# RWKV-7 state recurrence in a hybrid block: two precomputed 64x64 maps per chunk and head

**Profiler page.** One profiled execution on the slowest core, in us unless ns is written; L12 is line 12 of the kernel. 1 busy time (PEld: TensorE's weight loads), 2 busy tenths in 40 slices (PEclk: granted clock), 3 DMA queues, 4 the chain that ended last, 5 costly groups with the idle time before them and its releaser, 6 DMA issues.

```text
span 481.5 us, 10029 instructions; the slowest of 8 cores (466.9 to 481.5 us)
## 1 busy us (share of the span) xinstructions
PE 425.4 (88%) x4378; PEld 287.1 (60%) x4378; DVE 205.5 (43%) x330; ACT 183.5 (38%) x306; POOL 44.4 (9%) x93
## 2 busy tenths in 40 slices
PE   0999999999985769799999999999987949999773
PEld 0766777777454533487878767999964433444211
DVE  2966987468665594534223212244423160010003
ACT  3868888466437501700420212466520120120001
POOL 7101101101000001700000000022100000000000
PEclk9999999999989789969999958799986978999997
DMA  8956433080160278823553224920049999999970
GB/s 220 247 156 107 120 99 88 0 261 2 51 172 3 54 185 228 262 77 94 172 182 97 83 90 109 351 91 3 1 132 311 316 334 319 329 321 321 328 277 25
DMA packets 57084, 79.69 MB, mean 166 GB/s; under 512 B 3472, under 2 KB 25392, under 8 KB 57040
## 3 DMA queue, kind: packets, MB, share of 16 engines
q1 hardware_dynamic: 53072, 76.26, 52.1%
q10 hardware_dynamic: 3968, 2.79, 3.1%
HBM read 77.69 MB, written 1.05 MB: 164 GB/s over the span
## 4 chain that ended last, share of the span: by engine, by line
PE 73%; DMA 9%; ACT 8%; DVE 7%; issue 2%; ACTq 0%; SPq 0%; DVEq 0%
PE PS L510 20%; PE PS L473 17%; PE PS L693 8%; DMA panel<-w_down 6%; PE PS L525 5%; PE PS L834 3%; PE PS L845 3%; PE PS L781 2%; ACT diag L1027 2%; DMA xs<-xT 2%; PE PS L817 1%; PE PS L821 1%; PE PS L599 1%; PE PS L861 1%; PE PS L862 1%
## 5 line engine op out<-in xcount | busy, mean ns | idle before, releaser
L473 PE MATMUL PS<-r1h,whi 128*128 128x512 f32 x136 | 55.7, 410 | 13.3 <-DVE wlo L1252 13.3
L905 ACT ACTIVATE ytmp<-PS 128x512 f32<-128x512 f32 (+2 forms) x25 | 14.6, 583 | 121.4 <-PE PS L510 118.4
L473 PE MATMUL PS<-r1h,wlo 128*128 128x512 f32 x136 | 53.6, 394 | 0.0
L473 PE MATMUL PS<-r1l,whi 128*128 128x512 f32 x136 | 53.5, 393 | 0.0
L510 PE MATMUL PS<-ring,hown 128*64 128x128 f32 (+3 forms) x252 | 48.5, 422 | 4.1 <-DMA ring<-w_in 4.1
L473 PEld LDWEIGHTS PS<-r1h,whi 128*128 128x128 f32 x136 | 25.9, 190 | 27.8 <-DVE wlo L1252 12.9
L510 PE MATMUL PS<-panel,f 128*64 128x512 f32 x128 | 29.9, 600 | 6.5 <-DMA panel<-w_down 6.5
L510 PE MATMUL PS<-panel,hf 128*64 128x512 f32 x128 | 31.4, 639 | 1.7 <-issue 1.7
L525 PEld LDWEIGHTS PS<-fold,ytmp 128*128 128x128 f32 x176 | 24.4, 216 | 14.2 <-issue 9.7
L510 PEld LDWEIGHTS PS<-ring,hown 128*64 128x64 f32 (+1 forms) x252 | 17.8, 140 | 22.7 <-issue 18.4
L525 PE MATMUL PS<-fold,ytmp 128*128 128x64 f32 x176 | 27.3, 307 | 3.0 <-ACT ytmp L905 3.0
(11 more groups left out here) (238 smaller groups left out, 718.5 us busy)
## 6 DMA issues: line engine op xcount, KB each, us to landing
ring<-w_in SPq DMA_DIRECT2D x32, 512.0 KB, 5.6
panel<-w_up SPq DMA_DIRECT2D x16, 1024.0 KB, 18.2
panel<-w_down SPq DMA_DIRECT2D x16, 1024.0 KB, 16.6
raw<-w_in SPq DMA_DIRECT2D x16, 512.0 KB, 4.3
ring<-w_br SPq DMA_DIRECT2D x8, 512.0 KB, 4.7
panel<-w_br SPq DMA_DIRECT2D x4, 1024.0 KB, 8.4
panel<-w_out SPq DMA_DIRECT2D x4, 1024.0 KB, 12.7
xs<-xT SPq DMA_DIRECT2D x4, 512.0 KB, 9.1
```

The source lines that it names most:

```text
L473: r = mm(bank(bank_), w[n % 3][:, kc, :], x[:, kc, :], start=(kc == 0 and k == 0), stop=(kc == KC - 1 and k == 2))
L905: A(ytmp[j % 2][0:k, 0:ncol], bank(6 + j % 2)[0:k, 0:ncol], ACT.Copy).then_inc(S("job_ev"), 1)
```

**Starting point.**

| quantity | value |
|---|---|
| three timed executions | 481.93, 485.61, 493.74 us (median 485.61) |
| span of the profiled execution, slowest core | 481.5 us |
| spans of the 8 cores in it | 466.9 to 481.5 us |
| mean granted TensorE clock of the cores | 0.924 to 0.950 |
| TensorE matmul busy | 425.4 us (88%) |
| VectorE, ScalarE busy | 205.5 us, 183.5 us |
| HBM read | 77.69 MB |

**Reference program.**

```python
def step(S, inp):                       # per head, S is 64x64, scanned over the T tokens
    r_t, w_t, k_t, v_t, kk_t, a_t = inp
    s_kk = jnp.einsum('bhij,bhj->bhi', S, -kk_t)
    S = (S * w_t[:, :, None, :]
         + s_kk[..., :, None] * (kk_t * a_t)[:, :, None, :]
         + v_t[..., :, None] * k_t[:, :, None, :])
    return S, jnp.einsum('bhij,bhj->bhi', S, r_t)
...
def hybrid_layer(x, ...):
    h = rms_norm(x, pre_mix_g)
    proj = h @ w_in                      # attention q,k,v | r,k,v | low-rank w,a,g | branch gates
    ...
    y_attn = sink_window_attention(q, k, v, attn_sinks, rel_bias)
    y_rwkv = rwkv7_time_mix(rr, kr, vr, wd, ad, gd, ...)
    merged = (gates[:, :, 0] * (y_attn @ w_branch[0])
              + gates[:, :, 1] * (y_rwkv @ w_branch[1]))
    x = x + rms_norm((merged @ w_out).astype(x.dtype), post_mix_g)
    hf = rms_norm(x, pre_ffn_g)
    ff = jnp.square(jax.nn.relu(hf @ w_ff_up)) @ w_ff_down
    return x + rms_norm(ff.astype(x.dtype), post_ffn_g)
```

**Modification.** For each chunk and head two 64x64 maps are computed in the last level of the inversion, in place of UL: a state map M (identity plus inverse applied to the keys, times the scores' side) and a value map G (the same for the values, plus the scaled keys). For that the keys and scaled keys of 128 tokens are transposed at a time, four heads' pairs per bank, the inverse is applied to the keys (`solved_keys`), and both maps are formed (`maps`) and evicted with an addition. For the last chunk the readout takes the place of the keys, so that its maps give y itself. In the state part the values are transposed 128 tokens at a time for all chunks at once, and each chunk then takes one accumulated product per head: G with the values (issued one chunk ahead) plus M with the state, and one multiplication by the decay on VectorE. The additions of the old state, the copies of UV, BK, SV and S2 and the moves of wc and rt by DMA are gone. The 16 buffers of late weight panels are ordered anew and each waits only for what used its own room.

```diff
--- before.py
+++ after.py
...
-    bk = at_kib("bk", [KC, NCH, 2 * CH], 70)
+    bk = at_kib("bk", [2, KC, T], 70)
...
-    UL = [(at_kib(f"UL{2 * C}", [16, CH], 10 + 4 * C), at_kib(f"UL{2 * C + 1}", [16, CH], 26 + 4 * C))
-          for C in range(4)]
+    Bt = [at_kib(f"Bt{i}", [8, CH], 10 + 2 * i) for i in range(2)]
+    XB = [at_kib(f"XB{i}", [8, CH], 14 + 2 * i) for i in range(2)]
+    RBt = at_kib("RBt", [2, KC, 2, CH], 26)
+    St = at_kib("St", [KC, CH], 106)
+    Kt = at_kib("Kt", [8, CH], 108)
+    Vt = [at_kib(f"Vt{C}", [KC, 2, CH], k) for C, k in enumerate((102, 110, 114, 34))]
...
-    wide_at = [160, 168], [42, 50, 136, 144], [70, 78, 86, 94, 118, 126], [102, 110, 152, 176]
-    tail = [at_kib(f"panel{k}", [PKT, T], k) for ks in wide_at for k in ks]
-    n_ring, n_inv, n_state = (sum(len(ks) for ks in wide_at[:i]) for i in (1, 2, 3))
+    rooms = (
+        (42, (("lv_mm", 18),)), (50, (("lv_mm", 18),)),
+        (160, (("panel_mm", -2),)), (168, (("panel_mm", 0),)),
+        *((k, (("kt_mm", 8), ("rb_mm", 4))) for k in (70, 78, 86, 94)),
+        *((k, (("v_mm", 8), ("bvb", 1))) for k in (118, 126)), (176, (("g_mm", 1),)),
+        *((k, (("y_mm", 2),)) for k in (102, 110, 136, 144, 152)))
+    tail = [at_kib(f"panel{k}", [PKT, T], k) for k, _ in rooms]
+    XOWN_AT = 4
...
+    def m_map(c, e, m):
+        return RA[c // 2][64 * e:64 * e + 64, 8 * (m // 4) + 4 * (c % 2) + m % 4, 0:CH]
+    def g_map(c, e, m):
+        o = c % 2
+        return RA[c // 2][64 * o:64 * o + 64, 8 * (m // 4) + 2 * (m % 4) + e, CH:]
...
-            elif n < TAIL + n_ring:
-                sp.wait_ge(S("panel_mm"), TAIL - RING + PKT // PK * (n - TAIL + 1))
-            elif n < TAIL + n_inv:
-                sp.wait_ge(S("ul_mm"), 8)
-            elif n < TAIL + n_state:
-                sp.wait_ge(S("bvb"), 2)
-                sp.wait_ge(S("bk_mm"), 2 * (NCH - 1))
-                sp.wait_ge(S("v_mm"), 2 * NCH)
-                sp.wait_ge(S("ds_mm"), 2 * (NCH - 1))
             elif n < TAIL + len(tail):
-                sp.wait_ge(S("y_mm"), 2)
+                for name, value in rooms[n - TAIL][1]:
+                    sp.wait_ge(S(name), TAIL + value if name == "panel_mm" else value)
             else:
...
+        def keys_to_tokens(n):
+            after(pe, "xb_ev", n)
+            for mm_ in range(4):
+                r = tr(bank(3)[:, P * mm_:P * mm_ + P], bk[:, 0, 4 * (n % 2) + mm_, P * (n // 2):P * (n // 2) + P], ident[:])
+            r.then_inc(S("bt_mm"), 1)
+        def scaled_keys_to_tokens(n):
+            if n == 4:
+                pe.wait_ge(S("bvb"), 1)
+            after(pe, "kt_ev", n)
+            for mm_ in range(4):
+                r = tr(bank(4)[:, P * mm_:P * mm_ + P], bk[:, 1, 4 * (n % 2) + mm_, P * (n // 2):P * (n // 2) + P], ident[:])
+            r.then_inc(S("kt_mm"), 1)
+        def solved_keys(n):
+            C, hh = n // 2, n % 2
+            pe.wait_ge(S("bt_ev"), n + 1)
+            if C == 3:
+                pe.wait_ge(S("rb_ev"), 4)
+            for mm_ in range(4):
+                for e in range(2):
+                    for o in range(2):
+                        rows, c0 = slice(64 * o, 64 * o + 64), 64 * (2 * mm_ + e)
+                        keys = RBt[rows, 0, 4 * hh + mm_, e, :] if C == 3 and o == 1 else Bt[n % 2][rows, 2 * mm_ + e, :]
+                        r = mm(bank(3)[rows, c0:c0 + CH], X[rows, C, hcol(hh, e, mm_), :], keys, start=True, stop=True)
+            r.then_inc(S("xb_mm"), 1)
+        def maps(n):
+            C, hh = n // 2, n % 2
+            pe.wait_ge(S("xb_ev"), n + 1)
+            after(pe, "m_map", n)
+            after(pe, "g_map", n)
+            for mm_ in range(4):
+                for e in range(2):
+                    for g in range(2):
+                        for o in range(2):
+                            rows, c0 = slice(64 * o, 64 * o + 64), 64 * (2 * mm_ + e)
+                            out_ = bank(2)[rows, c0:c0 + CH] if g else bank(o)[64 * e:64 * e + 64, CH * mm_:CH * mm_ + CH]
+                            r = mm(out_, RA[C][rows, hcol(hh, e, mm_), CH * g:CH * g + CH], XB[n % 2][rows, 2 * mm_ + e, :],
+                                   start=True, stop=True)
+            r.then_inc(S("mg_mm"), 1)
...
+                    keys_to_tokens(4 * pair)
+                    scaled_keys_to_tokens(4 * pair)
                 for hh in range(2):
-                    if s == 1:
-                        after(pe, "ul_ev", 4 * pair + hh + 1)
-                        after(pe, "ul_ev_late", 4 * pair + hh + 1)
-                    for x in range(32):
-                        h, n, i = 8 * hh + x // 4, x // 2 % 2, x % 2
-                        o, half = (i + s) % 2, (n + i) % 2
-                        rows, cols_ = slice(64 * o, 64 * o + 64), slice(64 * half, 64 * half + 64)
-                        r = mm(bank(2 * i, 2)[cols_, CH * h:CH * h + CH], RA[2 * pair + i][rows, h, cols_],
-                               XT[rows, 2 * pair + i, h, :], start=True, stop=True)
-                        if x == 31:
-                            r.then_inc(S("ul_mm"), 1)
-                        if x % 16 == 15 and (s, hh, x) != (1, 1, 15):
-                            for i in range(x // 16 if (s, hh) != (1, 1) else 0, x // 16 + 1):
-                                piece(unit_slot[u] + 2 * hh + i)
+                    n = 4 * pair + 2 * s + hh
+                    solved_keys(n)
+                    piece(unit_slot[u] + 2 * hh)
+                    maps(n)
+                    if n % 4 < 3:
+                        keys_to_tokens(n + 1)
+                    piece(unit_slot[u] + 2 * hh + 1)
+                    if n % 4 < 3:
+                        scaled_keys_to_tokens(n + 1)
...
+        for n in range(8):
+            b = 2 + n % 3
+            if n < 3:
+                pe.wait_ge(S(("g_map", "xb_ev", "kt_ev")[n]), 8)
+            else:
+                pe.wait_ge(S(("v_even", "v_odd")[(n - 3) % 2]), (n - 3) // 2 + 1)
+            for mm_ in range(4):
+                r = tr(bank(b)[:, P * mm_:P * mm_ + P], vb[:, 4 * (n % 2) + mm_, P * (n // 2):P * (n // 2) + P], ident[:])
+            r.then_inc(S("v_mm"), 1)
+        def value_part(c, m, e):
+            o = c % 2
+            return mm(bank(2 * o + m // 4)[64 * e:64 * e + 64, CH * m:CH * m + CH], g_map(c, e, m),
+                      Vt[c // 2][64 * o:64 * o + 64, m, e, :], start=(m % 4 == 0), stop=False, skip_group_check=True)
+        def state_part(c, m, e):
+            return mm(bank(2 * (c % 2) + m // 4)[64 * e:64 * e + 64, CH * m:CH * m + CH], m_map(c, e, m),
+                      St[64 * e:64 * e + 64, m, :], start=False, stop=True, skip_group_check=True)
+        pe.wait_ge(S("m_map"), 8)
+        for g in range(2):
+            pe.wait_ge(S(("v_even", "v_odd")[g]), 4)
+            for m in range(4 * g, 4 * g + 4):
+                for e in range(2):
+                    value_part(1, m, e)
+                    r = value_part(0, m, e)
+            r.then_inc(S("s_mm"), 1)
+        for c in range(1, NCH):
+            for g in range(2):
+                pe.wait_ge(S("st"), 2 * (c - 1) + g + 1)
+                for m in range(4 * g, 4 * g + 4):
+                    for e in range(2):
+                        if c + 1 < NCH:
+                            value_part(c + 1, m, e)
+                        r = state_part(c, m, e)
+                r.then_inc(S("s_mm" if c + 1 < NCH else "y_mm"), 1)
...
+                    act.wait_ge(S("bt_mm"), n + 1)
+                    after(act, "xb_mm", n - 1)
+                    A(Bt[n % 2][:], v8(bank(3)), ACT.Copy).then_inc(S("bt_ev"), 1)
+                    act.wait_ge(S("xb_mm"), n + 1)
+                    after(act, "mg_mm", n - 1)
+                    A(XB[n % 2][:], v8(bank(3)), ACT.Copy).then_inc(S("xb_ev"), 1)
+                    act.wait_ge(S("kt_mm"), n + 1)
+                    after(act, "g_map", n)
+                    A(Kt[:], v8(bank(4)), ACT.Copy).then_inc(S("kt_ev"), 1)
+                    jobs_done(unit_slot[u] + 2 * hh, unit_slot[u] + 2 * hh + 2)
...
+                    n = 4 * pair + 2 * s + hh
+                    dve.wait_ge(S("mg_mm"), n + 1)
+                    m_out = RA[C][:, 8 * hh:8 * hh + 8, 0:CH].rearrange("p (o m) j -> p o m j", o=2)
+                    m_ps = bank(0, 2).rearrange("p (o m j) -> p o m j", o=2, j=CH)[:, :, 0:4, :]
+                    g_out = RA[C][:, 8 * hh:8 * hh + 8, CH:]
+                    eye = fold[:].unsqueeze(1)
+                    dve.wait_ge(S("kt_ev"), n + 1)
+                    if C < 3:
+                        TT(m_out, m_ps, eye.unsqueeze(1).to_broadcast([P, 2, 4, CH]), A_).then_inc(S("m_map"), 1)
+                        TT(g_out, v8(bank(2)), Kt[:], A_).then_inc(S("g_map"), 1)
+                    else:
+                        TT(m_out[:, 0], m_ps[:, 0], eye.to_broadcast([P, 4, CH]), A_)
+                        TT(m_out[:, 1], m_ps[:, 1], rt[:, 4 * hh:4 * hh + 4, :], A_).then_inc(S("m_map"), 1)
```

(152 more changed lines are left out.)

6 lines of the change are left out of this document (1 added, 5 removed).

**Predicted.** TensorE was taken to bound the kernel up to y, and the late second batch of weight panels the end behind it. y 2 us earlier plus 10 us from panel waits takes 12 off 485.6: 473 us, range 463 to 483.

**After the run.** The edit saved 3.0% of the run time.

The changed kernel took 468.53, 475.13, 478.3 and 470.29 us (median 472.71), the kernel before 481.93, 485.61, 493.74 and 484.47 us (median 485.04). The ratio is 0.970, 95% interval 0.963 to 0.978: 3.0% faster, about 14 us. The forecast was 473 us, 12 us less than before. The profiled execution took 468.53 us; its slowest core is core 6, before it was core 1.

The account below looks back on a forecast made before the run.

Parts of the forecast that it names:

- Inversion: Inversion: 64 transposes (8 us), 128 solved-key matmuls (8.5 us) and copy waits (2 to 4 us) added, 19 us more in all.
- The step that failed: Last level of the inversion: the two maps issue as many matmuls as UL did, so no time was added for them.
- The row of UL that was read: Profile row used as price for small matmuls in the inversion and state part: 1.06 us for 32 issues.
- State part: Chunks up to y: from about 46.5 us to about 25 us (5 + 2.1 + 7 x 2.6), 21 us less.
- Panel waits: Behind y: the 16.9 and 13.7 us waits for weight panels should vanish, with 10 us counted as won.
- 2 + 10 = 12 us: Whole kernel: y about 2 us earlier plus 10 us won on panel waits, 12 us of 485.6.
- The named way to lose: Last levels of the inversion: uncovered transpose, copy and product chain idles TensorE and lowers its clock; 15 us more, about 488 us.

**Why the forecast was right, and which terms were not.**

**The main cause.** In the kernel before the weight panels of the last layers set the end: 34 of 40 could only be issued once the last state update had freed their buffers, from 353.5 us on the slowest core, and the last of them landed at 471.05 us. The change moves that in two ways. First, the state part of 26.3 us in place of 57.9 outweighs 25.1 us more in the four inversion stages, so the last update comes earlier. Second, keys and values are turned into tokens ahead of the chunks, so eleven buffers instead of six are free before y and only 29 panels are left behind it. On the slowest core of each profile the last panel of the chain landed at 456.4 us instead of 471.1, and the span went from 481.5 to 466.8 us. With the maps but five of the eleven buffers freed only by the last state update, the kernel took 478.5 us, 1.5% under the kernel before (0.985, 0.980 to 0.990), and the last panel landed at 467.0 us; freeing them early brings it to 3.0% under (0.970, 0.963 to 0.978). By these ratios the two parts are about equal; the profiled executions give the five buffers more (spans 481.5, 477.4 and 466.8 us), so the split is known only roughly.

**That panels, not y, were the limit before is shown, not argued.** With half of the last product left out in the kernel before, the state part was 9.4 us shorter and the time changed by 0.3% (ratio 0.997, 0.990 to 1.005). And with the maps in place and five buffers held back, the state part was 6.8 us shorter than in the changed kernel while the kernel was 1.5% slower than it.

**Inversion, forecast 19 us longer: it grew by 25.** The two last levels grew by 22.5 us and the other levels by 2.6 us. The step that failed is the one that put nothing for the maps, because they issue as many matmuls as UL did, the product that they replace. The row of UL that was read, 1.06 us for 32 issues, came from a stretch at half the granted clock; at the full clock UL took 0.62 us for 32, and the maps are slower than UL for the same number of issues. Per step of 5.0 us the new work is 1.17 us of transposes, 1.08 of solved keys, 0.34 more for the 64 issues of the maps (1.60 for 1.25) and 0.39 of waiting for the copy of ScalarE: 2.98 us, times eight is 23.8. The transposes, the solved keys and the waits (forecast 8, 8.5 and 2 to 4 us; measured 9.4, 8.6 and 3.1) came near. For the solved keys that was luck: their price was the row of UL at half clock, and at full clock they happen to need about the same, 1.08 us for 32 issues. The readout products of the last chunk, now 16 issues in 0.9 us in each of four units instead of 32 in about 1.0 us in each of two, add 1.6 us.

**State part, forecast 21 us shorter, 25 left: it fell by 31.6, to 26.3.** The new length was near by two errors that cancel. A chunk takes 1.8 us rather than 2.6 where nothing disturbs it (the state updates of VectorE on core 6 start at 337.36, 338.29 and 339.13 us, two per chunk); on top of that come the stalls of issue, 3.6 to 5.5 us, and stretches at half the clock behind them, which the sum did not have. The old length was put too short, 46.5 us for 57.9: the y product behind the last chunk was left out. It is here, in the kernel before (count, then ns min/median/max, first and last start in us):

```profile
L862 PE MATMUL PS<-SV,rT x32: 218/312/366, 353.6 to 364.0; 64*64 64x64 f32 x32
```

From 353.4 to 364.0 us 64 issues took over 10 us. So y came 8.6 us earlier (0.8 from the start, 31.6 from the state part, less 23.8 for the inversion and the gate), not 2.

**Panel waits, forecast to vanish and to bring 10 us behind y: they did not vanish, and 5.9 us were won.** The step from the transposes of y to the end went from 114.1 to 108.2 us. Five of the 16 buffers still waited for y, so 29 of 40 panels were left behind it; at about 3.3 us each (1.05 MB at 314 GB/s) that is an estimate of 97 us, and on core 6 it was 101 us from y at 355.0 to the last landing at 456.4. The eleven early panels were in before y: from 350 to 356 us the DMA engines of core 6 moved 6 GB/s. Panel waits stayed in the chains of five of the eight cores. The 10 us were also too many for a limit wholly removed. Where no panel wait is left in the chain (cores 1, 4 and 7) the step is 106.5 to 106.9 us, TensorE's own length, so 114.1 could fall by 7.5 us at most. The forecast had compared 38.3 us for the last matrix with 27 us for its 128 issues alone; but other matmuls stand between them. TensorE was idle for only 6.5 of the 38.3 us, and without any wait (core 4 of the changed kernel) the matrix takes 30.1 us, from 416.74 to 446.80 us.

So 2 + 10 = 12 us stood for 8.6 + 5.9 = 14.5 us (medians of the cores); the time of the kernel fell by 3.0%, about 14 us. That the sum came so near is in part luck: one term was four times too small, the other nearly twice too large.

**The named way to lose did not happen.** The chain of copies cost 0.39 us per step and the granted clock stayed at 1.00 in nearly all of the two last levels (core 6: 1.00 from 240 to 300 us, 0.83 from 300 to 310).

**What the early panels cost.** While panels run beside the state part, TensorE stands idle in it with no semaphore to wait for (2.53 us on core 6, with 390 GB/s under way), and where a second stall follows at once it comes 256 of TensorE's own instructions later. The windows of core 6 between two such gaps (sum of us, then busy us and count for TensorE, its weight loads, VectorE, ScalarE, GpSimd, the granted clock, DMA share, GB/s):

```profile
341.80:347.95 6.15, 5.24 (x128) 5.06 (x128) 1.70 (x4) 0.00 (x0) 0.00 (x0) 0.72 1.01 380
347.95:352.80 4.85, 3.72 (x128) 3.58 (x128) 1.70 (x4) 0.00 (x0) 0.00 (x0) 1.00 0.18 68
```

128 matmuls and 128 weight loads, 256 instructions, in each. The second of them holds few transfers, and the stall at its end, 1.1 us at 352.9 us, came when the DMA engines moved 6 GB/s, so not all of this time is due to the panels. In total the stalls were 3.6 to 5.5 us per core with eleven early panels, 2.0 us or less with six, 5.6 to 9.2 us with nearly all of them freed early. That the gap is a late block of instructions is the reading that these counts support; the stall of one block was not timed by itself. The Trainium skill, "Runtime: NRT & Kernel Launch", section "Instruction fetch mechanics", says that instructions come through the engine's own DMA queue in blocks of 256, and that crossing a boundary is "mostly hidden". The trace agrees on the 256; in the state part of this kernel it is not hidden when 390 GB/s of weights are under way (2.53 us for the longest gap of core 6).

**What to carry to other kernels.**

Look for the event that releases the last long run of transfers: in the kernel before it was the last state update, not y, and 9.4 us taken out behind it were worth 1.3 us. A shorter serial part is worth most if it also frees its buffers earlier; but transfers moved beside a dense stream of small matmuls are not free, and freeing four more buffers brought no measurable gain. Price a matmul from a row at the full granted clock, and add up the whole stage from its first to its last instruction, so that a product between two loops isn't lost.

**What was unexpected of the hardware.**

- Small float32 matmuls of 64x64 differed in pace by where they stand in the array, at the full granted clock. Alternating over all four quarters (UL) an issue took 0.62 us / 32 = 19 ns, the maps, which use four unevenly, 1.60 / 64 = 25 ns, the solved keys, which only use the two on the diagonal, 1.08 / 32 = 34 ns, and the readout products of the changed kernel, which use one at a time, 0.9 / 16 = 56 ns. The Trainium skill, "TensorEngine Tiling (Array Packing)", section "Available Configurations", counts four 64x64 tiles; that rotating over four is nearly twice as fast as over two (19 and 34 ns) agrees with it.
- In the last product of the kernel before, each product over 128 rows is followed by one over 64 rows that adds to the same sums: 64 issues took over 10 us (two thirds of it at half the granted clock). No run separates the two possible reasons, the change of rows and the sum that the next matmul needs at once. With the 128-row ones gone, the other 32 took 1.1 us (first and last start 349.0 and 349.9 us):

```profile
L861 PEld LDWEIGHTS PS<-SV,rT x32: 129/135/135, 349.0 to 349.9; 64*64 64x64 f32 x32
```

- After the issue gap of 2.53 us the granted clock of core 6 went from 1.00 to 0.50 (0.50 from 344 to 346 us, while TensorE was busy all the time), and was back at 1.00 from 348 us. The second gap of 0.95 us was followed by no such drop. On the other seven cores too the first gap, 2.9 to 4.1 us long, was met or followed by a stretch at 0.50. That the gap is the cause is not shown: the clock of core 6 also was 0.82 on average from 320 to 330 us, where no such gap stood.
